# Gate steps ahead of the first attention unit, pooling of the samples behind each stream, and a second tanh tile

### Which function is being tuned?

```python
h = rmsnorm(x, norm_mix)
u, q, k, v, ga, gb = jnp.split(h @ w_in, SPLITS, axis=-1)
q = rmsnorm(q.reshape(B, S, N_HEADS, HEAD_DIM), q_norm)
k = rmsnorm(k.reshape(B, S, N_KV_HEADS, HEAD_DIM), k_norm)
...
ya = multiscale_pool(u, hist, pool_w, pool_b, pool_scale)   # windows 2, 4, 8, 16 on 4 channel groups,
                                                            # mean minus self, then a 128x128 map per group
yb = swa(q, k, v, sinks)                                    # 64-query blocks, own chunk and two before it
g_a = jax.nn.sigmoid(ga + b_gate[0])
g_b = jax.nn.sigmoid(gb + b_gate[1])
x = x + (g_a * (ya @ w_pool_proj) + g_b * (yb @ w_attn_proj)) @ w_out
```

### What does the change do?

Three gate steps stand ahead of the attention's first unit, in a new order of steps that begins with groups 0 and 1 of three column blocks; the last four pooling maps move behind the second of them. GpSimd makes the samples' window sums right behind those of each stream of the last group, in four buffers instead of two, and VectorE takes their difference behind that of the stream. There are two tanh tiles instead of one. The tiles `ub0`, `Su`, `mT0`, `ksT` and the second tanh tile get other places, and several waits are split or moved accordingly: the second gate loop's first steps wait for the banks they need, and not all for the last product.

```diff
+GATES = [(0, 0), (0, 1), (1, 0), (1, 1), (2, 0), (2, 1), (0, 2), (0, 3), (0, 4), (1, 2), (1, 3), (1, 4),
+         (2, 2), (2, 3), (2, 4)] + [(c, g) for c in range(3, 8) for g in range(NG)]
+AHEAD = 3
...
+    tg = [tg1, tg0]
+    Su, e = many("Su", 4, [128, 96], F32, mix_end)
...
         qk_stat(main_steps[-1])
-        for c in (3, 2, 1, 0):
-            pool_map(NG - 1, c)
...
-        for it in range(40):
-            c, g = it // NG, it % NG
+        for it, (c, g) in enumerate(GATES):
...
-            if it < NU:
-                scores(it)
+            u = it - AHEAD
+            if 0 <= u < NU:
+                scores(u)
             pe.wait_ge(RING[(BA + c) % NSLOT], "w", BA + c)
             if it:
                 pe.wait_ge(TG, it - 1)
+            else:
+                pe.wait_ge(QL, "q", NG - 1, 7)
...
             mm.then_inc(*PA(it))
+            if it == 1:
+                for c in (3, 2, 1, 0):
+                    pool_map(NG - 1, c)
...
             if k >= 4:
                 pe.wait_ge(TB, k - 4)
+            elif k == 0:
+                pe.wait_ge(EX, NU - 1)
+            elif k == 1:
+                pe.wait_ge(YT, NU - 1, 1)
+            elif k == 2:
+                pe.wait_ge(QC, NU - 1)
             else:
                 pe.wait_ge(MT, 39)
-                pe.wait_ge(QC, NU - 1)
...
-            if it:
-                act.wait_ge(MT, it - 1)
-            S.activation(out=tg[:, 0:n], in_=ps[:, 6, 0:n], func=AF.Tanh, scale=0.5, bias=hbg[:, c:c + 1]).then_inc(*TG(it))
+            if it:
+                act.wait_ge(QN, NG - 1, 7)
+            if it >= 2:
+                act.wait_ge(MT, it - 2)
+            S.activation(out=tg[it % 2][:, 0:n], in_=ps[:, 6, 0:n], func=AF.Tanh, scale=0.5, bias=hbg[:, c:c + 1]).then_inc(*TG(it))
...
+        def sample_pooled(c):
+            lo = MC0[NG - 1] - HALO + GW - 64
+            dve.wait_ge(SD, c)
+            for s in range(2):
+                V.scalar_tensor_tensor(out=ya[:, c, lo + 32 * s:lo + 32 * s + 32],
+                                       in0=sample_window(c)[:, 48 * s + 16:48 * s + 48], scalar=1.0 / 2 ** (c + 1),
+                                       in1=usT[:, c, 48 * s + 16:48 * s + 48], op0=ALU.mult,
+                                       op1=ALU.subtract).then_inc(*YS("sample", c, s))
...
             if x in due:
-                pooled(*due.pop(x))
+                pg, pc = due.pop(x)
+                pooled(pg, pc)
+                if pg == NG - 1:
+                    sample_pooled(pc)
...
-        for c in (3, 2, 1, 0):
-            pool_mapped(NG - 1, c)
...
                                    op1=ALU.mult).then_inc(*MT(it))
+            if it == 1:
+                for c in (3, 2, 1, 0):
+                    pool_mapped(NG - 1, c)
...
+                    pool.wait_ge(US, i, 1)
+                    if i < 2:
+                        pool.wait_ge(YS, "sample", i + 2, 1)
+                    windows(usT, Su[2 * (x % 2)], Su[2 * (x % 2) + 1], i, 96, SA, i).then_inc(*SD(i))
             if g == NG - 1:
 
                 for b in {("v", 1): [0], ("u", 0): [1, 2], ("q", 1): [3], ("q", 3): [4], ("q", 5): [5], ("q", 7): [6]}.get((kind, i), []):
                     pool.wait_ge(PJ, kind, g, i)
                     load(BA + b)
-                if (kind, i) == ("q", 5):
-                    pool.wait_ge(US)
-                    for c in range(4):
-                        if c:
-                            pool.wait_ge(YS, "sample", c - 1, 1)
-                        windows(usT, Su[0], Su[1], c, 96, SA, c).then_inc(*SD(c))
...
-            pool.wait_ge(PA, 5 * c + 4)
+            pool.wait_ge(PA, GATES.index((c, NG - 1)))
             load(BA + c + NSLOT)
```

More of the change, by code:

```diff
@@ L188, in program @@
     yt, e = at("yt", [128, 4, 128], BF16, e)
-    tg, e = at("tg", [128, GW], F32, e)
+    tg0, e = at("tg0", [128, GW], F32, e)
     assert e <= m0
@@ L204, in program @@
         mT.append(t)
-    ub, e = many("ub", 2, [128, 4, 16 + GW], F32, mt_off)
+    mix_end = e
+    ub1, e = at("ub1", [128, 4, 16 + GW], F32, mt_off)
+    ub0, e = at("ub0", [128, 4, 16 + GW], F32, e)
+    ub = [ub0, ub1]
     SS, e = many("S", 4, [128, 16 + GW], F32, e)
@@ L217, in program @@
     assert e <= x4
-    ksT, e = at("ksT", [128, 2, 2, 2, 2, 64], BF16, x4)
+    ksT, e = at("ksT", [128, 2, 2, 2, 2, 64], BF16, e)
     Vs, e = at("Vs", [128, 2, 2, 2, 2, 65], BF16, e)
@@ L222, in program @@
     usT, e = at("usT", [128, 4, 96], F32, e)
-    Su, e = many("Su", 2, [128, 96], F32, e)
     mT[0], e = at("mT0", [128, KC, GW - HALO], BF16, e)
+    tg1, e = at("tg1", [128, GW], F32, e)
     assert e <= ring_off
+    tg = [tg1, tg0]
+    Su, e = many("Su", 4, [128, 96], F32, mix_end)
     ps = nc.alloc_psum_tensor("ps", [128, 8, 512], F32)
@@ L561, in pe_program @@
             mm.then_inc(*GA(it))
[L562 to L565, removed]
+            if 0 <= u - 2 < NU:
+                turn(u - 2)
+            if 0 <= u - 1 < NU:
+                attend(u - 1)
             if it:
@@ L713, in act_program @@
         qk_rstd(main_steps[-1])
[L715 to L722, removed]
+        for it, (c, g) in enumerate(GATES):
+            u = it - AHEAD
+            if 0 <= u < NU:
+                kind, x = UNITS[u]
+                pt = PT[u % 2]
+                act.wait_ge(QN, NG - 1, 7)
+                act.wait_ge(SC, u)
+                if u >= 2:
+                    act.wait_ge(PV, u - 2, 1)
                 if kind == "m":
@@ L728, in act_program @@
                                               bias=cv_[:, col:col + 1])
-                    ex.then_inc(*EX(it))
+                    ex.then_inc(*EX(u))
                 else:
@@ L732, in act_program @@
                     S.activation(out=pt[0:64, 1, 0:256], in_=ps[0:64, 1, 0:256], func=AF.Exp, scale=0.125,
-                                 bias=cv_[0:64, C_ZERO:C_ZERO + 1]).then_inc(*EX(it))
-            c, g = it // NG, it % NG
+                                 bias=cv_[0:64, C_ZERO:C_ZERO + 1]).then_inc(*EX(u))
             n = MN[g]
@@ L737, in act_program @@
             act.wait_ge(CO, "gate bias")
+            act.wait_ge(XSP[NG - 1], "x")
+            act.wait_ge(HN, 2, NG - 1, KC - 1)
             if it:
-                act.wait_ge(MT, it - 1)
-            S.activation(out=tg[:, 0:n], in_=ps[:, 6, 0:n], func=AF.Tanh, scale=0.5, bias=hbg[:, c:c + 1]).then_inc(*TG(it))
+                act.wait_ge(QN, NG - 1, 7)
+            if it >= 2:
+                act.wait_ge(MT, it - 2)
+            S.activation(out=tg[it % 2][:, 0:n], in_=ps[:, 6, 0:n], func=AF.Tanh, scale=0.5, bias=hbg[:, c:c + 1]).then_inc(*TG(it))
         act.wait_ge(MT, 39)
@@ L941, in dve_program @@
         dve.wait_ge(QS, "q", NG - 1, 7)
[L942 to L952, removed]
+        dve.wait_ge(XSP[NG - 1], "x")
+        dve.wait_ge(UH, NG - 1, 0)
+        for it, (c, g) in enumerate(GATES):
+            u = it - AHEAD
+            if 0 <= u - 2 < NU:
+                replaced(u - 2)
+            if 0 <= u - 1 < NU:
+                weighted(u - 1)
+            if g == 2:
+                dve.wait_ge(US, 0, 1)
+                dve.wait_ge(OUT, "pool s")
+                for x in (NG - 2, NG - 1):
+                    dve.wait_ge(KSP[x])
+                    dve.wait_ge(VSP[x])
+                dve.wait_ge(VNI)
             dve.wait_ge(PA, it)
             dve.wait_ge(TG, it)
-            V.scalar_tensor_tensor(out=mT[g][:, c, :], in0=tg[:, 0:MN[g]], scalar=1.0, in1=ps[:, 7, 0:MN[g]], op0=ALU.add,
+            V.scalar_tensor_tensor(out=mT[g][:, c, :], in0=tg[it % 2][:, 0:MN[g]], scalar=1.0, in1=ps[:, 7, 0:MN[g]], op0=ALU.add,
                                    op1=ALU.mult).then_inc(*MT(it))
+            if it == 1:
+                for c in (3, 2, 1, 0):
+                    pool_mapped(NG - 1, c)
         for k in range(40):
@@ L986, in window, with sample_window @@
         return SS[pair] if c in (0, 2) else SS[pair + 1]
+    def sample_window(c):
+        pair = 2 * (u_at[NG - 1, c] % 2)
+        return Su[pair] if c in (0, 2) else Su[pair + 1]
     u_at = {s: n for n, s in enumerate((g, i) for k, g, i in main_steps if k == "u")}
@@ L1199, in sp_program @@
         sp.wait_ge(PA, 39)
+        sp.wait_ge(MT, 39)
         sp.wait_ge(OUT, "pool s")
```

### What did one profiled run look like?

One profiled execution on the slowest core, in us unless ns is written; L12 is line 12 of the kernel. 1 busy time (PEld: TensorE's weight loads), 2 busy tenths in 40 slices (PEclk: granted clock), 3 DMA queues, 4 the chain that ended last, 5 costly groups with the idle time before them and its releaser, 6 DMA issues.

```text
span 1503.4 us, 23154 instructions; the slowest of 8 cores (1501.5 to 1503.4 us)
## 1 busy us (share of the span) xinstructions
PE 1433.7 (95%) x8282; PEld 785.4 (52%) x8282; DVE 633.5 (42%) x1191; ACT 388.1 (26%) x638; POOL 163.7 (11%) x237
## 2 busy tenths in 40 slices
PE   4788999999999988996999999999999999999999
PEld 1344555555555545553677555555555555555554
DVE  1324523512432276565566444486253262243225
ACT  3441011011011244664555322243101101100110
POOL 1001000000000006635000000153000000000000
PEclk9889999999999999998999999999999999999999
DMA  9705142042001233206011361215513204100005
GB/s 221 169 0 85 21 74 39 1 71 42 15 15 29 43 148 111 34 14 96 15 32 33 89 183 30 43 50 81 97 21 49 51 15 70 30 15 1 1 24 208
DMA packets 43727, 88.80 MB, mean 59 GB/s; under 512 B 25472, under 2 KB 27072, under 8 KB 42336
## 3 DMA queue, kind: packets, MB, share of 16 engines
q0 software_dynamic: 16464, 48.14, 20.0%
q1 hardware_dynamic: 27152, 39.18, 8.0%
HBM read 114.97 MB, written 18.38 MB: 89 GB/s over the span
## 4 chain that ended last, share of the span: by engine, by line
PE 92%; DVE 3%; ACT 2%; issue 2%; DMA 1%; POOL 0%; DVEq 0%; ACTq 0%; SPq 0%; POOLq 0%
PE ps L387 42%; PE ps L405 21%; PE ps L467 5%; PE ps L559 4%; PE ps L587 4%; PE ps L593 4%; PE ps L610 3%; DVE hT L777 2%; PE ps L570 2%; PE ps L528 1%; PE ps L492 1%; PE ps L369 1%; DMA X<-xin 1%; PE ps L454 1%; PE ps L461 1%
## 5 line engine op out<-in xcount | busy, mean ns | idle before, releaser
L387 PE MATMUL ps<-hT,ring 128*128 128x448 bf16 (+1 forms) x3520 | 662.6, 351 | 27.2 <-DVE hT L777 25.9
L387 PEld LDWEIGHTS ps<-hT,ring 128*128 128x128 bf16 x3520 | 347.3, 99 | 340.1 <-issue 44.5
L791 DVE TENSOR_TENSOR Abuf<-ps,sl 128x448 bf16<-128x448 f32 (+1 forms) x220 | 134.5, 611 | 527.3 <-PE ps L387 508.6
L405 PE MATMUL ps<-Abuf,Wo 128*128 128x448 bf16 (+1 forms) x1760 | 330.9, 347 | 0.0
L663 ACT ACTIVATE sl<-ps 128x448 bf16<-128x448 f32 (+1 forms) x220 | 117.0, 533 | 755.1 <-PE ps L387 752.7
L405 PEld LDWEIGHTS ps<-Abuf,Wo 128*128 128x128 bf16 x1760 | 172.2, 98 | 150.7
L810 DVE SCALAR_TENSOR_TENSOR X<-ps,X 128x448 f32<-128x448 f32 (+1 forms) x320 | 195.6, 611 | 118.4 <-PE ps L405 115.5
L996 POOL DMA_DIRECT2D ring<-wst x71 | 38.1, 540 | 1019.5 <-PE ps L387 764.8
L777 DVE SCALAR_TENSOR_TENSOR hT<-X,colv,rstd 128x448 bf16<-128x448 f32 (+1 forms) x120 | 85.5, 743 | 25.6 <-ACT rstd L651 25.6
L467 PE MATMUL ps<-hT,ring 128*128 128x448 bf16 (+2 forms) x480 | 93.9, 347 | 0.0
L467 PEld LDWEIGHTS ps<-hT,ring 128*128 128x128 bf16 x480 | 47.4, 99 | 38.8 <-issue 0.2
(11 more groups left out here) (100 smaller groups left out, 801.3 us busy)
## 6 DMA issues: line engine op xcount, KB each, us to landing
ring<-wst POOLq DMA_DIRECT2D x63, 512.0 KB, 6.0
Wo<-wo POOLq DMA_DIRECT2D x12, 768.0 KB, 15.0
X<-xin SPq DMA_DIRECT2D x10, 896.0 KB, 31.6
xsp<-X SPq DMA_DIRECT2D x5, 1792.0 KB, 5.7
X<-xsp SPq DMA_DIRECT2D x5, 1792.0 KB, 18.4
y_out<-X SPq DMA_DIRECT2D x6, 896.0 KB, 3.6
ring<-wst POOLq DMA_DIRECT2D x8, 384.0 KB, 6.6
Wo<-wo POOLq DMA_DIRECT2D x4, 512.0 KB, 19.1
```

Source lines behind the costliest of these rows:

```text
L387: mm = T.matmul(ps[:, bk, 0:n], lhsT=w[:, kc, 128 * half:128 * half + 128], rhs=hT[:, kc, c0s[g]:c0s[g] + n], start=(kc == 0), stop=(kc == ...
L405: mm = T.matmul(ps[:, bk, 0:n], lhsT=Wo[qi % 2][:, jj, 128 * m:128 * m + 128], rhs=Abuf[:, jj, c0s[g]:c0s[g] + n], start=(jj == 0), stop=( ...
L791: V.tensor_tensor(out=Abuf[:, j - QUARTERS[qi][0], c0s[g]:c0s[g] + n], in0=ps[:, ffn_bank[f, kind, qi, a, b, 1], 0:n], in1=slt[i % 3][:, 0:n],
```

### How long did it take before?

| | before |
|---|---|
| time, median of 3 runs | 1505.53 us |
| the profiled execution's own time | 1504.49 us |
| its span | 1503.4 us (cores 1501.5 to 1503.4) |
| TensorE busy | 1433.7 us, 95% |
| VectorE, ScalarE, GpSimd busy | 633.5, 388.1, 163.7 us |
| mean granted TensorE clock | 0.985 |
| granted clock from 700 to 720 us | 0.68 |

### What did the forecast say?

TensorE was taken to set the time, 95% of the span. Scores 2.1 us earlier, 5.6 us of steps and 1.8 us made 9.5 us; 1.5 us at the other end stood against 1.5 us of new waits: 1496.0 us, range 1492.5 to 1500.5.

### Faster or slower?

Change in run time: -0.72%.

The kernel after runs at 0.9928 of the time of the kernel before, 95% interval 0.9906 to 0.9949.

The account below looks back on a forecast made before the run.

Parts of the forecast that it names:

- Three gate steps leave the attention for the hole: TensorE's idle 8.54 us before the attention: three gate steps moved there take about 5.6 us of work from behind it.
- The opening scores start 2.1 us earlier: Start of the attention: opening scores at 707.9 against 710.00 before, once VectorE has drained the maps.
- 1.5 us of new waits: Loss of about 1.5 us: VectorE stands behind GpSimd's sums while it still has heads to normalize.
- The first scores and gate product no longer run slow and wait for the table load: Attention's start: about 1.8 us more won, as scores and gate no longer start slow and wait for the table.
- Waits at the other end: First gate loop's end: tanh waits, 1.7 us less the longest, 0.9, and last product's, 1.0, mostly go: 1.5 us.
- The way to the other side: GpSimd issues second and third gate weights some 5 us later; landing late, with VectorE delaying last heads: about 1509 us.

### Why was the prediction right?

The main cause of the measured 0.9928 is that gate steps now stand in the stretch in which TensorE waited 8.54 us for the samples' sums. With all of the change but the early sums, so that the sums come late as before, the mixer won 9.23 us of the 10.94 us of the whole change; 1.21 us of the 9.23 belong to the waits split at the head of the second gate loop, and some 8.0 us are left for the steps. With the early sums alone it won 5.26 us. The parts aren't additive, for both fill the same hole.

The prediction named this cause and forecast 9.5 us, 1496.0 us; measured were 1494.44 and 1494.83 us. It was not luck: each of its four terms is found in the traces, two of them larger than forecast and none with the wrong sign. Opening scores are the products of the first attention unit, the last head statistic is TensorE's last product ahead of the hole, and the hole is the wait of 8.54 us. Term by term, measured between the two traces:

- *Three gate steps leave the attention for the hole, 5.6 us* (the rows that it names give 5.5). 5.53 us: 1.63 us twice for 320 columns and 2.27 us once for 448, by the starts of the products after.
- *The opening scores start 2.1 us earlier, against 1.5 us of new waits.* Counted from the key product of the last group, they start 0.32 us earlier, the forecast net being 0.6. The new waits are where they were looked for: with the sums behind each stream, VectorE waits for GpSimd and normalizes a head late, and the last head statistic comes 1.14 us later, both in the change and with the early sums alone; with all but the early sums it does not. Without this delay the scores would have come some 1.5 us earlier (0.32 + 1.14, an estimate), so both parts were put too high, 2.1 and 1.5, and the errors partly cancel.
- *The first scores and gate product no longer run slow and wait for the table load, 1.8 us.* 2.48 us: from the opening scores to the third TensorE took 8.37 us before and takes 5.89 after. With products of no use in the hole of the kernel before, so that the clock stayed up, it took 7.54 us; so 0.83 us of this is the clock. The other 1.65 us are waits for ScalarE's exponentials and table load. The load isn't saved: after, it stands in the hole, where the second gate step waits 1.62 us for the first tanh.
- *Waits at the other end, the last steps of the first gate loop, 1.5 us.* This is the term most mis-sized: it was 2.54 us. The prediction added up the idle times of the waits, 0.8 us for the tanh and 1.0 us for the last product, less a little, but each wait also costs some 0.16 us of overlap between one group of products and the next. By their starts the last four steps before took 2.90, 2.60, 2.60 and 3.48 us, where the last step after, behind which nothing waits any more, takes 2.26. With the old common wait and one tanh tile put back the second loop began 1.21 us later, so the split waits are worth that; the other 1.3 us are left, by elimination, to the attention units that now lie between these steps, as they did in that run too. They come three steps later than before: four steps had no attention between them then, one has none now.

These make 10.87 of the 10.94 us. The Trainium skill, Perfetto Trace Analysis, opens with the warning that matmul busy time is a bad metric for how close a kernel is to roofline, "because matmuls are pipelined"; the trace agrees that they are, a row of four products lasting 0.92 us where the next begins after 0.76.

The way to the other side, gate weights that land late because their loads stand behind the sums, did not come. Counted from the key product, GpSimd issued the second and third at +24.60 us after, against +19.04 before, 5.56 us later and as forecast, but no product of the loop waits for its weights. VectorE did hold up the last heads, by no more than the 1.14 us above.

That the early sums add little once the steps stand in the hole was not foreseen as such; the prediction priced both parts only together. On top of the steps they bring the opening scores from +39.00 to +37.30 us after the last group's key product, 1.7 us, where alone they brought 5.26.

What the change leaves is 4.86 us of TensorE's waits between the last head's product and the opening scores: 0.70, 1.26, 1.62 and 1.28 us. The third holds the table load, which stands behind the wait for the gate product though ScalarE was idle for 0.91 us before it; whether an earlier load would win anything wasn't tried.

### What carries over to other kernels?

When the busiest engine waits on a slow chain of others, find work for it that needs nothing from that chain: that brought 9.23 us here, 1.21 of them by waits split elsewhere; making the chain itself early brought 5.26 us, and both together only 10.94. Price two cures for one hole together and not as a sum. Take the cost of a wait from the starts of the instructions around it, in a stretch of the same work with and without it, and not from the idle column alone.

### What did the runs show of the hardware?

The clock did not follow the idle time just ahead alone. In the kernel after, and in the one with all of the change but the early sums, TensorE does the same just ahead of the first gate step: it waits 0.70 us, makes one product, waits 1.26 us. Two stretches of each, the busy time of the engines and then the granted clock (PEclk), the DMA share and GB/s; first the kernel after, from the start of the first gate step, then the kernel without the early sums:

```profile
701.00:701.50 0.50, 0.45 (x4) 0.36 (x5) 0.17 (x1) 0.50 (x1) 0.37 (x2) 1.00 1.01 160
701.50:702.10 0.60, 0.60 (x6) 0.45 (x5) 0.42 (x1) 0.08 (x1) 0.25 (x2) 1.00 1.07 164
```

```profile
699.60:700.10 0.50, 0.45 (x3) 0.32 (x4) 0.17 (x1) 0.50 (x1) 0.00 (x0) 0.89 1.14 187
700.10:700.60 0.50, 0.50 (x3) 0.29 (x2) 0.33 (x1) 0.07 (x1) 0.00 (x0) 0.50 1.08 147
```

The clock stays at 1.00, the level of 2.4 GHz, in one and falls to 0.50, that of 1.2 GHz, in the other, and so on all eight cores: the first gate product takes 1.25 us on each after and 1.99 to 2.17 us without the early sums. Further back the two differ: the one that kept its clock had also waited 1.00 us some 14 us earlier, the other had none noted since the key product of the last group. What tells them apart stays open.

The table load took 1.28 us in each of these traces, and the tanh began right behind it, 1.30 us after its start both before and after. The Trainium skill, ScalarE: Activation LUTs, What ACT_TABLE_LOAD costs, gives about 1283 ns for the load, which agrees, and about 1380 ns more for a drain at each switch of sets, of which no trace here shows anything.
